# One transformer layer on eight cores: a reordered state-space path, outputs on two row halves, and ScalarE's copies ahead of the exponential

**Profile.** One profiled execution on the slowest core, in us unless ns is written; L12 is line 12 of the kernel. 1 busy time (PEld: TensorE's weight loads), 2 busy tenths in 40 slices (PEclk: granted clock), 3 DMA queues, 4 the chain that ended last, 5 costly groups with the idle time before them and its releaser, 6 DMA issues.

```text
span 956.6 us, 18571 instructions; the slowest of 8 cores (940.0 to 956.6 us)
## 1 busy us (share of the span) xinstructions
PE 762.7 (80%) x5712; PEld 437.8 (46%) x5785; DVE 503.3 (53%) x1028; ACT 408.8 (43%) x814; POOL 421.9 (44%) x911
## 2 busy tenths in 40 slices
PE   0746888886688698788765667999999899898996
PEld 0524546333445455455443445655644344343442
DVE  2568738798678467857853423341154333343342
ACT  2467644774265556746755331421432112021120
POOL 3479960007999999999999700000000000000000
PEclk9979988998798799989986765985899999999998
DMA  9878240014363348457809110000720040311403
GB/s 179 216 201 133 29 105 1 29 45 128 38 86 32 69 69 132 103 92 102 129 11 242 46 36 32 1 1 1 262 91 1 23 153 1 121 57 37 140 0 133
DMA packets 104057, 79.08 MB, mean 83 GB/s; under 512 B 77824, under 2 KB 92504, under 8 KB 102104
## 3 DMA queue, kind: packets, MB, share of 16 engines
q1 hardware_dynamic: 77784, 61.08, 23.3%
q0 software_dynamic: 25504, 16.52, 12.8%
q10 hardware_dynamic: 672, 0.29, 0.2%
HBM read 79.46 MB, written 29.34 MB: 114 GB/s over the span
## 4 chain that ended last, share of the span: by engine, by line
PE 56%; DVE 11%; issue 9%; ACT 9%; POOL 8%; DMA 4%; SPq 3%; DVEq 0%; ACTq 0%; POOLq 0%
PE ps L299 56%; POOL SCG L478 4%; ACT PT L1169 2%; POOL BA L478 2%; DVE SCG L1226 2%; SPq L340 2%; DVE HB L1226 2%; DMA xin<-x 1%; DVE PT L1226 1%; DVE qbf L1226 1%; DMA szr<-szb_d 1%; ACT rden L1151 1%; ACT rden L1150 1%; DMA out<-xres 1%; ACT QKT L1026 1%
## 5 line engine op out<-in xcount | busy, mean ns | idle before, releaser
L299 PE MATMUL ps<-WA,xnT 128*128 128x512 bf16 (+1 forms) x986 | 160.5, 318 | 49.3 <-DVE qbf L1226 44.1
L299 PEld LDWEIGHTS ps<-WA,xnT 128*128 128x128 bf16 x1024 | 82.2, 104 | 119.1 <-issue 75.6
L299 PE MATMUL ps<-xnT,wg 128*128 128x512 bf16 x501 | 115.0, 379 | 0.6
L1226 DVE TENSOR_TENSOR PT<-PT,s_band 128x1024 bf16<-128x1024 bf16 (+2 forms) x64 | 62.9, 985 | 65.1 <-ACT PT L1169 64.9
L1169 ACT ACTIVATE PT<-ps 128x1024 bf16<-128x1024 f32 (+2 forms) x64 | 61.0, 954 | 69.3 <-PE ps L299 69.1
L1219 ACT ACTIVATE sga<-ps,bias 128x512 f32<-128x512 f32 x32 | 22.0, 687 | 142.1 <-PE ps L299 142.1
L299 PEld LDWEIGHTS ps<-xnT,wg 128*128 128x128 bf16 x512 | 50.1, 98 | 60.4
L478 POOL TENSOR_TENSOR SX<-SUE,PRE 128x64 bf16<-128x64 f32 x127 | 70.4, 555 | 0.0
L299 PE MATMUL ps<-wo,mixT 128*128 128x512 bf16 x251 | 60.3, 401 | 11.3 <-DVE mixT L1226 10.9
L299 PE MATMUL ps<-QKT 64*128 64x128 bf16 (+3 forms) x624 | 50.1, 288 | 23.4 <-ACT PT L1169 11.5
L299 PE MATMUL ps<-PT,VA 128*128 128x64 bf16 (+3 forms) x496 | 55.8, 281 | 6.9 <-DVE PT L1226 6.9
(11 more groups left out here) (183 smaller groups left out, 1574.2 us busy)
## 6 DMA issues: line engine op xcount, KB each, us to landing
xin<-x SPq DMA_DIRECT2D x16, 512.0 KB, 8.0
xres<-x SPq DMA_DIRECT2D x16, 512.0 KB, 4.0
out<-xres SPq DMA_DIRECT2D x16, 512.0 KB, 4.7
VA<-vtok SPq DMA_DIRECT2D x64, 64.0 KB, 3.7
wg_d<-w_in POOLq DMA_DIRECT2D x4, 1024.0 KB, 9.8
wg<-wg_d SPq DMA_DIRECT2D x4, 1024.0 KB, 12.8
wa_d<-w_in POOLq DMA_DIRECT2D x15, 256.0 KB, 4.7
WA<-wa_d SPq DMA_DIRECT2D x3, 1280.0 KB, 6.0
```

Source lines behind the costliest of these rows:

```text
L299: return T.matmul(out, lhsT, rhs, start=start, stop=stop, skip_group_check=True)
L1226: return V.tensor_tensor(out=out, in0=in0, in1=in1, op=op)
```

**Timings so far.**

| | us |
|---|---|
| median of 3 runs | 955.72 (955.25 to 957.46) |
| profiled execution, whole time | 957.68 |
| its span on the slowest core (core 6) | 956.6 |
| spans of the eight cores | 940.0 to 956.6 |
| TensorE busy | 762.7 |
| VectorE, ScalarE, GpSimd busy | 503.3, 408.8, 421.9 |

**Computes.**

```python
h = rms_norm(x, norm_w)
u_a, z_a, q, k, v, z_b, g = split(h @ w_in)            # x is (8, 2048, 1024), w_in is (1024, 6144)
q, k = rope(rms_norm(q)), rope(rms_norm(k))            # 24 query heads, 8 key heads, 64 wide
# three dilated band attentions (128/1, 512/4, 2048/16), merged by their log-sum-exp
y_b = (attn * silu(z_b)) @ w_proj_attn
y_s = S5_forward(u_a) + S5_backward(u_a) + D * u_a     # 32 groups of 16 channels, 64 complex states
v1, v2 = split(gelu(y_s) @ w_glu + b_glu)
y_a = (v1 * sigmoid(v2) * silu(z_a)) @ w_proj_ssm
out = x + (sigmoid(g_a) * y_a + sigmoid(g_b) * y_b) @ w_out
```

**Patch.** Eight things change; the computation stays the same.

1. Early loads: `load_x(9)` to `load_x(15)` go ahead of the loads of C. The identity is loaded second instead of last on ScalarE's queue. ScalarE's exponential and sine for the powers move from round 4 to round 2, ahead of two weight casts. GpSimd issues the weights of u at its first `BA` product and those of z_b at its thirteenth, instead of ahead of them, and stores of weights move along by one.
2. VectorE's ten output matrices have a scratch of their own (`SC`) and no longer wait for `BA`; the other six go to GpSimd, between its products and its scan.
3. Every second "ut" piece is evacuated by VectorE (semaphore `utv`).
4. Scan entries: ScalarE copies the second half of each pair to a smaller `SE` and the first half to `SX`, both out of PSUM; VectorE reads its first operand out of PSUM. The bank is free when VectorE is done.
5. Late ring order: yf, yf, yb, yb for two half groups; their matmuls on the two row halves stand in turn, into two banks.
6. TensorE's wait for `fin` moves from ahead of the late ring to its piece 6.
7. The four multiplications `HB` by `szr` move behind the forward evacuations of the first block.
8. In an attention slot `qk_evac` stands ahead of the exponential.

```diff
-        for gb in range(8):
-            out += [("yf", 8 * blk + gb), ("yb", 8 * blk + gb)]
+        for gb in range(0, 8, 2):
+            out += [(kind, 8 * blk + gb + gp) for kind in ("yf", "yb") for gp in range(2)]
...
-    M.SE = [sb("SE%d" % i, P2_ + 2048 * i, [128, 512], F32) for i in range(4)]
+    M.SE = [sb("SE%d" % i, P2_ + 1024 * i, [128, 2, 128], F32) for i in range(4)]
+    M.SC = [sb("SC%d" % i, P2_ + 4096 + 2304 * i, [128, 4, 9, 16], F32) for i in range(2)]
...
-        if kind in ("sf", "sb"):
-            return S("sev"), 2 * n + (1 if kind == "sf" else 2)
-        if kind == "bex":
-            return S("bexv" if n % 2 else "bex"), n // 2 + 1
+        if kind in ("bex", "ut"):
+            return S(kind + "v" if n % 2 else kind), n // 2 + 1
...
+        for i in range(9, 16):
+            load_x(i)
         Y.wait_ge(S("wa_cast"), 5)
...
-        load_x(9)
...
-        for i in range(10, 16):
-            load_x(i)
...
-                if k % 2 == 0 and k < 10:
-                    store_WA(1, k // 2)
+                if k == 0:
+                    w_in_cols(M.wU[:], 0, 512, "d_wu")
+                elif k in (2, 4, 6, 8, 10):
+                    store_WA(1, k // 2 - 1)
+                elif k == 12:
+                    w_in_cols(M.wzb[:], 3584, 512, "d_wzb")
...
-        G.wait_ge(S("ca"), 16)
+        G.wait_ge(S("ca"), NCA)
+        for n in range(16 - NCA):
+            dst, c1, f1, c2, f2 = output_factors((NCA + n) // 2)[n % 2]
+            if n:
+                G.wait_ge(S("ga"), n)
+            gt(M.SCG[0][:], c1, f1, ALU.mult).then_inc(S("gam"), 1)
+            gt(M.SCG[1][:], c2, f2, ALU.mult).then_inc(S("gam"), 1)
+            G.wait_ge(S("gam"), 2 * n + 2)
+            gt(dst, M.SCG[0][:], M.SCG[1][:], ALU.subtract).then_inc(S("ga"), 1)
...
-        T.wait_ge(S("fin"), 32)
         T.wait_ge(S("qkt"), 64)
...
+            elif m == 4:
+                T.wait_ge(S("exp"), 80)
+            elif m == 6:
+                T.wait_ge(S("fin"), 32)
             if kind in ("yf", "yb"):
+                if n % 2:
+                    continue
+                if m >= 7:
+                    T.wait_ge(*freed(LATE, m - 7))
...
                     for lo, hi, c0 in segs:
                         if d == 0:
-                            mm(o_[lo:hi], M.UTr[:, 2 * g2 + gp, c0:c0 + hi - lo], M.Wt[:, 2 * g2 + gp, :], True, False)
+                            for gp in range(2):
+                                mm(ps[(m + gp) % 8][lo:hi, cols], M.UTr[:, 2 * g2 + gp, c0:c0 + hi - lo],
+                                   M.Wt[:, 2 * g2 + gp, :], True, False)
                         for k, ca in enumerate((M.CAre, M.NCAim)):
-                            ins = mm(o_[lo:hi], M.SX[rows, 16 * d + g2, k, c0 + 1:c0 + 1 + hi - lo],
+                            for gp in range(2):
+                                rows = slice(64 * gp, 64 * gp + 64)
+                                ins = mm(ps[(m + gp) % 8][lo:hi, cols], M.SX[rows, 16 * d + g2, k, c0 + 1:c0 + 1 + hi - lo],
...
             if i == 2:
-                A.wait_ge(S("d_wa0"), 32)
-                for blk in (0, 1):
-                    A.activation(out=M.WA[:, :, blk, :], in_=M.WAf[:, :, blk, :], func=AF.Copy).then_inc(S("wa_cast"), 1)
-            if i == 4:
                 A.wait_ge(S("pw_e"), 1)
...
-                A.activation(out=M.SE[k % 4][:], in_=pt[:], func=AF.Copy).then_inc(S("sev"), 1)
-                if k:
-                    s_first(k - 1)
-                if k == 31:
-                    s_first(k)
+                first, second = pairs(pt[:], d)
+                A.activation(out=M.SE[k % 4][:], in_=second, func=AF.Copy)
+                A.activation(out=M.SX[:, 16 * d + n, :, 2:257:2], in_=first, func=AF.Copy).then_inc(S("se"), 1)
...
+                if hp < 3 and 3 <= t < 19:
+                    qk_evac(16 * (hp + 1) + t - 3)
                 if t < NG:
                     kind, i = GLIST[t]
...
-                    if 3 <= t < 19:
-                        qk_evac(n + t - 3)
...
-        V.wait_ge(S("ba"), 16)
...
+            elif kind == "ut" and n % 2 == 1:
+                V.wait_ge(S("ut_mm"), n + 1)
+                V.tensor_copy(out=M.UT[:, 2 * n:2 * n + 2, :].rearrange("p g c -> p (g c)"), in_=ps[m % 8][:]).then_inc(S("utv"), 1)
...
-                V.wait_ge(S("sev"), k + 1)
-                first, second = pairs(M.SE[k % 4][:], d)
+                V.wait_ge(S("se"), k + 1)
+                first, second = pairs(ps[m % 8][:], d)[0], M.SE[k % 4]
...
-                if d == 1 and NCA + n < 16:
-                    output_matrix(NCA + n)
...
-        for v in range(4):
-            V.wait_ge(S("d_szr"), 16 * (v + 1))
-            tt(M.HB[v][:], M.HB[v][:], M.szr[:], ALU.mult).then_inc(S("hbz"), 1)
...
+            elif kind == "gelu" and n < 4:
+                V.wait_ge(S("d_szr"), 16 * (n + 1))
+                tt(M.HB[n][:], M.HB[n][:], M.szr[:], ALU.mult).then_inc(S("hbz"), 1)
```

More of the change, by code:

```diff
@@ L411, in sync_program @@
             Y.dma_start(out=szb_d[q % 4, :, 512 * (q // 4):512 * (q // 4) + 512], in_=M.szb[q % 3][:]).then_inc(S("d_szb%d" % (q % 3)), 16)
-        Y.wait_ge(S("ut"), 16)
+        Y.wait_ge(S("ut"), 8)
+        Y.wait_ge(S("utv"), 8)
         Y.dma_start(out=ut_d, in_=M.UT[:].rearrange("p g c -> p (g c)")).then_inc(S("d_ut"), 16)
@@ L801, in tensor_program @@
                     T.wait_ge(S("bexv"), 8)
-                    T.wait_ge(S("ut"), 16)
+                    T.wait_ge(S("ut"), 8)
+                    T.wait_ge(S("utv"), 8)
                 for ri in range(2):
@@ L811, in tensor_program @@
         T.wait_ge(S("se"), 32)
-        T.wait_ge(S("ca"), 16)
+        T.wait_ge(S("ca"), NCA)
+        T.wait_ge(S("ga"), 16 - NCA)
         T.wait_ge(S("bbb"), 1)
@@ L1039, in scalar_program @@
         A.dma_start(out=M.identf[:], in_=dr["c_identf"]).then_inc(S("d_ll"), 16)
+        A.dma_start(out=M.ident[:], in_=dr["c_ident"]).then_inc(S("d_id"), 16)
         for ri, nm in enumerate(("ssm_lam_re", "ssm_lam_im")):
@@ L1046, in scalar_program @@
         A.dma_start(out=M.drow[:], in_=dr["ssm_d"].rearrange("(g h) -> g h", h=16)).then_inc(S("d_bias"), 16)
-        A.dma_start(out=M.ident[:], in_=dr["c_ident"]).then_inc(S("d_id"), 16)
         A.preload_act_table_set("natural_log_exp_and_others")
@@ L1094, in scalar_program @@
                 A.preload_act_table_set("natural_log_exp_and_others")
+            if i == 2:
+                A.wait_ge(S("d_wa0"), 32)
+                for blk in (0, 1):
+                    A.activation(out=M.WA[:, :, blk, :], in_=M.WAf[:, :, blk, :], func=AF.Copy).then_inc(S("wa_cast"), 1)
         A.preload_act_table_set("silu_and_others")
-        def s_first(k):
-            A.wait_ge(S("sev"), k + 1)
-            A.activation(out=M.SX[:, 16 * (k % 2) + k // 2, :, 2:257:2], in_=pairs(M.SE[k % 4][:], k % 2)[0],
-                         func=AF.Copy).then_inc(S("se"), 1)
         for m, (kind, n) in enumerate(EARLY):
@@ L1106, in scalar_program @@
                              func=AF.Copy).then_inc(S("u"), 1)
-            elif kind == "ut":
+            elif kind == "ut" and n % 2 == 0:
                 A.wait_ge(S("ut_mm"), n + 1)
@@ L1128, in scalar_program @@
                     A.wait_ge(S("ba"), 16)
+                    A.wait_ge(S("ca"), NCA)
                     A.wait_ge(S("bbb"), 1)
@@ L1331, in vector_program @@
         V.wait_ge(S("ct"), 8)
-        V.wait_ge(S("ba"), 16)
-        def output_matrix(n):
+        for n in range(NCA):
             dst, c1, f1, c2, f2 = output_factors(n // 2)[n % 2]
@@ L1340, in output_matrix @@
                 V.wait_ge(S("nai"), 1)
-            tt(M.SCG[0][:], c1, f1, ALU.mult).then_inc(S("cam"), 1)
-            tt(M.SCG[1][:], c2, f2, ALU.mult).then_inc(S("cam"), 1)
+            tt(M.SC[0][:], c1, f1, ALU.mult).then_inc(S("cam"), 1)
+            tt(M.SC[1][:], c2, f2, ALU.mult).then_inc(S("cam"), 1)
             V.wait_ge(S("cam"), 2 * n + 2)
-            tt(dst, M.SCG[0][:], M.SCG[1][:], ALU.subtract).then_inc(S("ca"), 1)
-        for n in range(NCA):
-            output_matrix(n)
+            tt(dst, M.SC[0][:], M.SC[1][:], ALU.subtract).then_inc(S("ca"), 1)
         for m, (kind, n) in enumerate(EARLY):
@@ L1377, in vector_program @@
         V.wait_ge(S("ba"), 16)
-        V.wait_ge(S("ca"), 16)
+        V.wait_ge(S("ca"), NCA)
+        V.wait_ge(S("ga"), 16 - NCA)
         V.memset(M.VA[1][:, :, :, 64:128], 1.0).then_inc(S("va_two"), 1)
```

24 lines of the change are left out of this document (9 added, 15 removed).

**Outcome.** The kernel now needs 7.3% less time.

The changed kernel takes 887.51 us (median; 882.56 to 889.82), the kernel before 956.59 (955.25 to 958.78): ratio 0.9269, 95% interval 0.9221 to 0.9317. Timed once more beside the first experiments it took 882.13, ratio 0.9218 (0.9178 to 0.9259). In some executions of any of these kernels half of the cores, those of one die, show a lower clock from end to end and take some per cent longer; they are left out of all times here. The forecast was 894 in a range of 875 to 914.

The account below looks back on a forecast made before the run. No single engine was taken as the bound: TensorE ends the chain for 56% of the span, five other engines and queues share the rest. 7 + 6.5 + 9 + 3.5 + 8.4 + 27 = 61.4 us off 955.7 gives 894, range 875 to 914.

Parts of the forecast that it names:

- To the u projections: Start to first u projection: earlier powers block and x tiles 9 to 15 ahead of C gain 7 us, ends 3 and 8.
- 3.7 us of ScalarE work gone from this iteration: Early loop: moving the exponential and sine block frees 3.7 us there; with the 4.65 wait, up to 8.3 gained.
- To the first scan entries: From u projections to first scan entry: shorter waits for VectorE's matrices and ScalarE's UT evacuations gain 6.5 us, ends 0 and 7.5.
- The scan entries: First scan entry to scores: six output matrices leave VectorE, TensorE's 39.5 us plus 1 remain; 9 us gained, ends 5 and 10.
- The attention: Attention: query and key copies ahead of the exponential gain net 3.5 us; ends a gain of 9, a loss of 7.
- 6.6 us at the ends of pairs: Attention: waits for copies at the two slots ending a pair shrink by 1.8 and 0.4 us, 6.6 in all.
- The loss: Attention: exponential put off by up to 0.86 us in twelve slots behind denominators, charged 0.25 each, 3 us.
- Into the outputs: Start of outputs: TensorE's 4.17 us waits for the last quotient and for VectorE's evacuation both go, 8.4 us gained.
- The outputs: Both output blocks: row halves run together and share the Wt matmul; 10.3 and 17.6 us less, taken as 27.
- rival 2: Outputs: denser work keeps the 2.4 GHz level, 12 us more gained, 882 us; chance 0.14.
- Rivals 1 and 4: Outputs: 1, halves run one after another, 910 us, chance 0.15; 4, each half change drains the array, 960 us, 0.03.
- rival 3: Attention: the put-off exponential is on the path in every slot, costing 19 us instead of gaining 3.5; 916 us, chance 0.08.

Follow-up runs that it names:

- three edits together: Changed kernel with rotary multiplications in round 3, normalised queries ahead of the small pieces, and eight instead of ten output matrices on VectorE: 876.61 us, ratio 0.9119.

**Why the prediction was right, point by point.**

**To the u projections: 7 predicted, 0.7 found.** The moves happened: the block runs at 37.66, GpSimd's wait of 12.94 us is 1.29, and ScalarE waits for no late tile 9.

```profile
37.66 0.43 ACT L1107 ACTIVATE pw_ex<-pw_ex 128x288 f32<-128x288 f32 x1
...
40.23 1.70 POOL L477 TENSOR_TENSOR pwi<-pw_ex,pw_an 128x288 f32<-128x288 f32 x1 [1.29 <-ACT pw_an L1110]
```

The term that failed is "3.7 us of ScalarE work gone from this iteration". Counted from tile 4, the new order of the tiles with the block left in round 4 starts u 85.6 us later where the kernels with the old order have 90.4 and 91.1: some 5 us gained, about the 4.65 of the wait. The eight kernels that move the block too and leave the rest of the loop alone have 88.8 to 91.6: instead of giving 3.7, the move took 3 to 6 back. Ten microseconds sooner, GpSimd's products stand beside other work of VectorE, and I had charged that contention to GpSimd's products alone. The later first projection, 3.5 us of it, is covered, as the prediction has it: it is as late in the kernel with the rotary multiplications in round 3, where u starts soonest.

Which meeting costs the most, the runs show in part. The two rotary multiplications take 3.1 us together in all eight of these kernels and 1.4 to 1.9 in the three where u starts 83.9 to 85.6 after tile 4 (block late, multiplications early, three edits together); two different edits undo this meeting, and both bring u forward. The norms meet the products too. In the changed kernel run again, VectorE's and GpSimd's timelines:

```profile
68.42 3.38 DVE L1246 SCALAR_TENSOR_TENSOR xnb<-xin,stat,normw 128x1024 bf16<-128x1024 f32 x1
...
70.86 2.08 POOL L477 TENSOR_TENSOR BA<-SCG,SCG 128x512 bf16<-128x512 f32 x1
```

A norm that takes 1.28 alone took 3.38, and the product behind it 2.08 instead of 1.27. The sixteen norms sum to 24.0 us per core before (mean of eight), 25.3 and 26.7 in the two profiles of the changed kernel, 23.6 with the block back in round 4 and 23.9 with the rotary multiplications in round 3; these add 1.7 where they collide. But with three edits together the norms sum to 25.2 and u starts early all the same, so they don't set it by themselves. That all of the lost gain is contention is likely, not shown.

**To the first scan entries: 6.5 predicted, 6.6 found**, in part by luck. VectorE's matrices were to be done near 143 (116 and 24 are 140) and ended at 151.4, since an instruction took about twice as long while GpSimd multiplied, until 135:

```profile
133.88 1.65 DVE L1240 TENSOR_TENSOR SC<-CT,pwn 128x576 f32<-128x576 f32 x1
135.46 0.74 DVE L1240 TENSOR_TENSOR SC<-CT,pwr 128x576 f32<-128x576 f32 x1
```

Had u started near 118, as forecast, TensorE would have wanted VectorE near 147 and waited; what covered the step is that u itself was late, and the transpositions began at 150.5. With the rotary multiplications in round 3, where u starts at 116.7, TensorE does wait 0.2 to 1.4 us for Bex on seven of the eight cores, and the stage takes 41.6 us. The Trainium skill (SBUF — State Buffer, SBUF: two separate sides) has the port pair that VectorE's two-input work shares with GpSimd as an exclusive lock; the 1.65 against 0.74 agrees.

**The scan entries: 9 predicted, 8.8 found.** The six matrices made all of it, and the PSUM operand cost nothing. VectorE by line, after, then before:

```profile
L1381 DVE SCALAR_TENSOR_TENSOR SX<-ps,M,ST 128x128 bf16<-128x128 f32 x64 | 19.7, 356 | 0.4 <-DVE ST L1377 0.4
L1377 DVE SCALAR_TENSOR_TENSOR ST<-ps,M,SE 128x128 f32<-128x128 f32 x64 | 19.4, 344 | 6.2 <-ACT SX L1152 6.2
```

```profile
L1370 DVE SCALAR_TENSOR_TENSOR SX<-SE,M,ST 128x128 bf16<-128x128 f32 x64 | 20.0, 357 | 0.0
L1366 DVE SCALAR_TENSOR_TENSOR ST<-SE,M 128x128 f32<-128x128 f32 x64 | 19.4, 341 | 4.6 <-ACT SE L1134 4.6
```

The 8.3 us that the prediction estimated from the TRN2 errata of the Trainium skill (VectorE: DVE Perf Modes) are not there.

**The attention: 3.5 predicted, some 4.5 found**, the size right and the places not confirmed: of the 6.6 us at the ends of pairs little is to be seen (0.9 a pair in the two pairs that gain), and most of what the copies gave went into other waits. The loss was also counted over too many slots: in three pairs the copies stand behind denominators in nine slots (t = 9, 13 and 17 of each), not in twelve.

**Into the outputs: 8.4 predicted, and both waits went.** But the term was mis-sized for its place: beside the alternated outputs the second wait is 10.18 us, not 4.17, and the waits hold the first block at the lower clock. Put back, they cost 18.6 us over attention and first block.

**The outputs: 27 predicted.** The mechanism and its size at the low clock are right to a tenth: 0.66 per group and 14.0 us of work in the first block. Beyond it rival 2 came true: the clock stayed up, 14.0 became 9.0 and 24.3 became 16.6 busy, 12.7 us, where the rival had 12. What the prediction did not see is that the alternation is itself what keeps the level in the second block. Rivals 1 and 4 are refuted by the 0.44; rival 3 by the 4.5. So the total was near by luck: 6 us lost early stand against 12 gained late.

**What to carry to other kernels.**

Alternate 64-row matmuls between the row halves, into two banks: here a group went from 0.76 to 0.44 us at one clock, and in the second block TensorE held 2.4 GHz where the same matmuls half by half fell to 1.2. When work in front of a wait gets shorter and what ends the wait does not move, the wait grows by as much, so price the two edits together, not one by one. Before work is moved earlier on GpSimd, look which two-input work of VectorE it will meet, and charge both engines.

**What the runs showed of the hardware that was not expected.**

A TensorE that is busy without a gap can still drop to 1.2 GHz: with one row half at a time it fell after 5.7 and 4.1 us (clock 1.00, then 0.50), with both halves in turn the second block stayed at 1.00 for 17.9 us, on every core of every profile. What it does just before matters too: behind a wait of 4.16 us, in which the clock fell, the same alternated first block ran at 0.50 throughout, on all eight cores of the kernel with the output order alone. So alternating kept the level and did not bring it back.

And in the first block it does not always keep it. With the queries moved ahead, two of eight cores entered the block at 1.00 and fell inside it, though TensorE was busy; they took 14.8 and 14.9 us for 11.2. One of them, core 2, with the columns of the earlier trace rows:

```profile
532.85:533.65 0.80, 0.80 (x15) 0.48 (x12) 0.00 (x0) 0.45 (x1) 0.42 (x1) 1.00 0.00 0
533.70:547.70 14.00, 12.74 (x152) 7.13 (x148) 7.22 (x11) 6.94 (x12) 0.00 (x0) 0.50 0.00 1
```

Both had waited 1.6 to 1.7 us just ahead of the last matmuls of the attention. With three edits together one core fell so behind such a wait and two others, behind 1.60 and 1.78 us, did not; what decides is open.
